# Two-layer trunk on eight cores: the last token tile of the first two gate and up pieces goes behind the other four, and the tables are loaded twelve weights later

## What was changed

Within the first group of each layer the order of piece and tile becomes: tiles 0 to 3 of piece 0, tiles 0 to 3 of piece 1, tile 4 of both, then the other five pieces as before. TensorE, ScalarE and VectorE follow this order. The last tile's norm sum and root stand in front of tile 2 of piece 0, and its scalings are cut in two halves, behind the products of tiles 2 and 3. The block of table and cache loads in GpSimd's queue comes twelve weights later, in front of the first down weight.

```diff
+TABLES_LATER = 12
...
+def hidden_order(gi):
+    grp = FF_GROUPS[gi]
+    if gi:
+        return [(jj, ti) for jj in range(len(grp)) for ti in range(NTL)]
+    out = [(jj, ti) for jj in range(2) for ti in range(NTL - 1)] + [(0, NTL - 1), (1, NTL - 1)]
+    return out + [(jj, ti) for jj in range(2, len(grp)) for ti in range(NTL)]
+
+
+LATE_SUMS = (0, 2)
+LATE_ROOT = (0, 2)
+LATE_SCALE = [(0, 2), (0, 3)]
...
             for gi, grp in enumerate(FF_GROUPS):
-                for jj, j in enumerate(grp):
-                    for ti, (c0, c1) in enumerate(tiles):
-                        n = c1 - c0
-                        if ti == NTL - 1 and j == 0:
-                            norm_sums(*late_norm)
...
+                for jj, ti in hidden_order(gi):
+                    j = grp[jj]
+                    c0, c1 = tiles[ti]
+                    n = c1 - c0
+                    if gi == 0 and (jj, ti) == LATE_SUMS:
+                        norm_sums(*late_norm)
...
-                for j in grp:
-                    for ti in range(NTL):
-                        if ti == NTL - 1 and j == 0:
-                            norm_root(*late_norm)
-                        silu(l, j, ti, SG_NO[l, j, ti])
+                for jj, ti in hidden_order(gi):
+                    if gi == 0 and (jj, ti) == LATE_ROOT:
+                        norm_root(*late_norm)
+                    silu(l, grp[jj], ti, SG_NO[l, grp[jj], ti])
...
-    SG_AT = [(l, j, ti) for l in range(2) for j in range(NFF) for ti in range(NTL)]
+    SG_AT = [(l, FF_GROUPS[gi][jj], ti) for l in range(2) for gi in range(3) for jj, ti in hidden_order(gi)]
...
-                        if ti == NTL - 1 and j == 0:
-                            norm_scale(*late_norm)
...
+                    e.tensor_tensor(out=SB[:, jj, c0:c1], in0=SG[:, SG_NO[l, j, ti] % 3, 0:n],
+                                    in1=ps[:, bank["up", l, j, ti], 0:n],
+                                    op=ALU.mult).then_inc(*done("prod", l, j, ti))
+                    if gi == 0 and (jj, ti) in LATE_SCALE:
+                        q = LATE_SCALE.index((jj, ti))
+                        norm_scale(*late_norm, ks=range(4 * q, 4 * q + 4))
...
-            if n == N_CONV_IN + NW + 2:
+            if n == N_CONV_IN + NW + 2 + TABLES_LATER:
```

More of the change, by code:

```diff
@@ L453, in ffn @@
             for gi, grp in enumerate(FF_GROUPS):
-                for jj, j in enumerate(grp):
-                    for ti, (c0, c1) in enumerate(tiles):
-                        n = c1 - c0
-                        if ti == NTL - 1 and j == 0:
-                            norm_sums(*late_norm)
[L459 to L467, removed]
+                for jj, ti in hidden_order(gi):
[4 more added lines that the diff above has]
+                        norm_sums(*late_norm)
+                    bg, bu = take(("silu", l, j, ti)), take(("prod", l, j, ti))
+                    bank["gate", l, j, ti], bank["up", l, j, ti] = bg, bu
+                    for kind, b in (("gate", bg), ("up", bu)):
+                        w = weight(kind, l, j)
+                        for k in range(NCH):
+                            pe.wait_ge(*at("norm_out", ni, norm_tile(ni, ti), k))
+                            mm = e.matmul(ps[:, b, 0:n], lhsT=w[:, k, :], rhs=H[:, k, c0:c1],
+                                          start=k == 0, stop=k == NCH - 1)
+                        mm.then_inc(*done(kind + "_ps", l, j, ti))
                 ng = len(grp)
@@ L892, in ffn @@
             for gi, grp in enumerate(FF_GROUPS):
-                for jj, j in enumerate(grp):
-                    for ti, (c0, c1) in enumerate(tiles):
-                        n = c1 - c0
-                        if ti == NTL - 1 and j == 0:
-                            norm_scale(*late_norm)
[L898 to L904, removed]
+                for jj, ti in hidden_order(gi):
+                    j = grp[jj]
+                    c0, c1 = tiles[ti]
+                    n = c1 - c0
+                    if gi > 0:
+                        dve.wait_ge(*at("down_ps", l, gi - 1, NCH - 1, ti))
+                    dve.wait_ge(*at("silu", l, j, ti))
+                    dve.wait_ge(*at("up_ps", l, j, ti))
+                    e.tensor_tensor(out=SB[:, jj, c0:c1], in0=SG[:, SG_NO[l, j, ti] % 3, 0:n],
[4 more added lines that the diff above has]
+                        norm_scale(*late_norm, ks=range(4 * q, 4 * q + 4))
                 before = (mixer, NCH - 1, NTO - 1 if l else NTL - 1) if gi == 0 else ("down_add", l, gi - 1, NCH - 1, NTL - 1)
```

## The computation

```python
def rms_norm(x, g):
    xf = x.astype(jnp.float32)
    y = xf * lax.rsqrt(jnp.mean(xf * xf, axis=-1, keepdims=True) + EPS)
    return (y * g.astype(jnp.float32)).astype(x.dtype)

def swiglu(x, w_gate, w_up, w_down):
    return (jax.nn.silu(x @ w_gate) * (x @ w_up)) @ w_down

def trunk(x, ...):
    for i in range(DEPTH):                       # DEPTH = 2, D_MODEL = 1024, D_FF = 2816
        h = rms_norm(x, g_mix[i])
        y = conv_mixer(h, ...) if i % 2 == 0 else swa_prompt(h, ...) or swa_sample(h, ...)
        x = x + y
        x = x + swiglu(rms_norm(x, g_ffn[i]), w_gate[i], w_up[i], w_down[i])
    return rms_norm(x, g_final), ...
```

## The kernel as it stood

| what | us |
|---|---|
| median of 3 runs (lowest to highest) | 1513.54 (1513.01 to 1515.11) |
| the profiled execution's own time | 1511.11 |
| span of the profiled core in the trace | 1509.6 |
| TensorE matmul busy | 1446.1 (96%) |
| VectorE busy | 650.9 (43%) |
| ScalarE busy | 430.9 (29%) |
| gate and up matmuls (L465), busy | 654.4 |
| TensorE idle in front of them, put down to the scaling (L857) | 7.4 |
| down matmuls (L445), busy | 387.2 |

### Its profile

One profiled execution on the slowest core, in us unless ns is written; L12 is line 12 of the kernel. 1 busy time (PEld: TensorE's weight loads), 2 busy tenths in 40 slices (PEclk: granted clock), 3 DMA queues, 4 the chain that ended last, 5 costly groups with the idle time before them and its releaser, 6 DMA issues.

```text
span 1509.6 us, 22882 instructions; the slowest of 8 cores (1505.6 to 1509.6 us)
## 1 busy us (share of the span) xinstructions
PE 1446.1 (96%) x8114; PEld 749.5 (50%) x8114; DVE 650.9 (43%) x1126; ACT 430.9 (29%) x776; POOL 147.9 (10%) x277
## 2 busy tenths in 40 slices
PE   3899999989999999999999999988999999999996
PEld 1345555545555555555556444454555555555553
DVE  1766556722242124322277477762224222422257
ACT  3522223421101110011245678852110111011143
POOL 1000000110000000000001222220000000000000
PEclk9999999999999999999999999999999999999998
DMA  9349322561221212212104988873122222222124
GB/s 202 103 60 146 49 32 29 49 92 27 37 40 31 41 25 41 42 29 42 29 1 72 143 134 134 131 117 48 29 42 43 36 33 38 43 36 40 31 64 181
DMA packets 64076, 95.95 MB, mean 64 GB/s; under 512 B 17088, under 2 KB 33984, under 8 KB 63936
## 3 DMA queue, kind: packets, MB, share of 16 engines
q0 software_dynamic: 47744, 70.96, 31.9%
q1 hardware_dynamic: 16224, 23.54, 6.5%
HBM read 153.16 MB, written 14.30 MB: 111 GB/s over the span
## 4 chain that ended last, share of the span: by engine, by line
PE 91%; DVE 3%; issue 2%; ACT 2%; DMA 1%; SPq 1%; DVEq 0%; ACTq 0%
PE ps L465 43%; PE ps L445 25%; PE ps L428 11%; PE ps L553 7%; DVE H L857 2%; PE ps L615 1%; PE ps L406 1%; PE ps L620 1%; PE ps L580 1%; DMA X<-xT 1%; PE ps L402 1%; PE ps L521 0%; SPq L1114 0%; ACT REC L822 0%; DVE YST L857 0%
## 5 line engine op out<-in xcount | busy, mean ns | idle before, releaser
L465 PE MATMUL ps<-H,WR 128*128 128x448 bf16 (+1 forms) x3520 | 654.4, 347 | 8.0 <-DVE H L857 7.4
L465 PEld LDWEIGHTS ps<-H,WR 128*128 128x128 bf16 x3520 | 340.6, 97 | 320.6 <-issue 14.8
L445 PE MATMUL ps<-SB,WR 128*128 128x448 bf16 (+1 forms) x2080 | 387.2, 347 | 0.0
L902 DVE TENSOR_TENSOR SB<-SG,ps 128x448 bf16<-128x448 f32 (+1 forms) x220 | 133.7, 608 | 510.1 <-PE ps L465 508.5
L715 ACT ACTIVATE SG<-ps 128x448 f32<-128x448 f32 (+1 forms) x220 | 117.3, 533 | 722.0 <-PE ps L465 722.0
L445 PEld LDWEIGHTS ps<-SB,WR 128*128 128x128 bf16 x2080 | 200.8, 97 | 183.5
L1103 POOL DMA_DIRECT2D WR<-wp x266 | 140.7, 530 | 1273.9 <-PE ps L465 602.1
L888 DVE TENSOR_TENSOR X<-X,ps 128x448 f32<-128x448 f32 (+1 forms) x280 | 169.7, 608 | 161.3 <-PE ps L445 160.8
L428 PE MATMUL ps<-H,WR 128*128 128x448 bf16 (+1 forms) x960 | 192.6, 358 | 8.2 <-DVE H L857 7.6
L428 PEld LDWEIGHTS ps<-H,WR 128*128 128x128 bf16 x960 | 93.5, 98 | 106.2 <-issue 22.1
L685 ACT ACTIVATE SQ<-X 128x448 bf16<-128x448 f32 (+2 forms) x160 | 85.5, 566 | 118.4 <-DVE X L888 79.2
(11 more groups left out here) (84 smaller groups left out, 469.0 us busy)
## 6 DMA issues: line engine op xcount, KB each, us to landing
WR<-wp POOLq DMA_DIRECT2D x234, 256.0 KB, 5.3
X<-xT SPq DMA_DIRECT2D x8, 896.0 KB, 19.9
WR<-wp POOLq DMA_DIRECT2D x32, 224.0 KB, 4.1
yT<-YST SPq DMA_DIRECT2D x4, 1792.0 KB, 6.4
Bscr<-REP SPq DMA_DIRECT2D x1, 3072.0 KB, 35.8
X<-xT SPq DMA_DIRECT2D x8, 225.0 KB, 11.0
yT<-YST SPq DMA_DIRECT2D x4, 320.0 KB, 5.3
TB<-Bscr POOLq DMA_DIRECT2D x2, 512.0 KB, 12.6
```

The lines of the kernel that those rows point to most:

```text
L445: mm = e.matmul(ps[:, b, 0:n], lhsT=w[:, k, :], rhs=src[:, k, c0:c1], start=k == 0, stop=k == npl - 1)
L465: mm = e.matmul(ps[:, b, 0:n], lhsT=w[:, k, :], rhs=H[:, k, c0:c1], start=k == 0, stop=k == NCH - 1)
L902: e.tensor_tensor(out=SB[:, jj, c0:c1], in0=SG[:, SG_NO[l, j, ti] % 3, 0:n], in1=ps[:, bank["up", l, j, ti], 0:n], op=ALU.mult).then_inc(* ...
```

## Forecast, written ahead of the run

TensorE was taken to set the time where the change acts. The gain was 7.7 - 1.7 + 6.6 = 12.6 us, less a little for a slow stretch, giving 1501.5 us, range 1499.5 to 1504.5.

## Measured

The edit saved 1.0% of the run time.

The changed kernel took 1498.01 us (median of 4, 1497.06 to 1499.17) where the kernel before took 1513.54: a ratio of 0.990, 95% interval 0.9888 to 0.9913, so 13.2 to 17.0 us less.

What follows compares the result with a forecast made beforehand.

Steps and rivals of the forecast that it cites:

- both waits: TensorE's stops before the fifth token tile of the first gate and up piece: 7.7 us lost in layer 0, 6.6 in layer 1.
- one wait comes back in layer 0: At the up bank of piece 1, tile 1: root and scalings take 10.6 us against 9.1 of matmuls, about 1.7 us wait.
- the moved table block: 18 us of loads after twelve more weights, ahead of down weights not needed for over 40 us: should cost nothing.
- the second piece's weights: Needed some 11 us sooner in the feed-forward; before, they queued behind the tables until 305.05.
- The feared starving of the down pieces: Strongest way to slower: table block in the feed-forward layer delays down pieces 18.6 us, about 1520 us; chance of slower 0.03.
- layer 0's loss: Tile 3 to tile 4 of the first piece: 11.45 us against 3.03 undisturbed and about 0.76 for the sum, some 7.7 lost.
- a little: Unsized deduction from the 12.6 us gain, for a slow stretch after layer 0's bank wait.

## Afterwards

### Why the prediction had the cause and missed the size

The main cause of the gain: in the kernel before, the last token tile's norm sum stood directly in front of the tile that needs it, so TensorE waited for the root and the first scaling (3.5 us in layer 0, 3.3 in layer 1), was then fed one matmul per scaling (0.60 us each in layer 0, 0.47 in layer 1), and ran part of what followed at half its clock. The change puts six tiles of matmuls between them. The stretch from the first gate to the first down matmul fell from 114.97 to 108.36 us in layer 0 and from 107.32 to 100.61 in layer 1 (means of eight cores), and the rest of the spans stayed at 1285.5 us. These 13.3 us are most of the 15.5 between the medians, 1513.54 and 1498.01. With the new order and the late tables kept but the sum put back directly in front of its tile, the stretches were 114.8 and 108.5 us and the time that of before (ratio 1.0007, 0.9997 to 1.0018).

- **The forecast said that both waits go, because 18 us of matmuls then stand between the sum and its tile.** Right. Less distance gave less: with the sum moved two tiles ahead in the old order, and the tables not moved, the gain was 2.9 to 7.3 us. The last tile was still fed by the scalings, the clock still fell behind it, and the two slowest cores waited 3.0 and 3.4 us for weights. The old place of the sum with only its tile moved back, four tiles away, was not run.
- **The forecast said that one wait comes back in layer 0, about 1.7 us for the PSUM bank that the root keeps until the eighth scaling.** Right in the cause: there was a wait of 1.50 us, and with the root in SBUF instead the stretch fell from 108.36 to 106.69 us, 1.67 us. The size was luck in part: the terms given, 10.6 us of chain less 9.1 us of matmuls, make 1.5 us and not 1.7.
- **The forecast said that the moved table block costs nothing, and that the second piece's weights need the move.** Right. With the tables left early, the same order waited 2.7 us on one core and 9.4 on another for those weights, and only 3.5 to 8.3 us were gained. The feared starving of the down pieces did not happen: the block ends 40 us before the first down matmul. Moving the tables alone shortened neither stretch.
- **The forecast put layer 0's loss at 7.7 us, out of a sum of 12.6 us.** This term was mis-sized. It was read on one core, the slowest, and there it fits: 114.35 - 106.69 = 7.66 us. But that core had the smallest loss of all eight; the others lost up to 8.75 us, and the mean is 8.3. The difference is the slow clock, as the wait itself was the same 3.52 us: on the slowest core 10 us behind the norm sum ran at a mean clock of 0.67; on core 3 13 us ran at 0.61. So the two stretches give 6.6 + 6.7 = 13.3 us, not 12.6.
- **The forecast took off "a little", some 0.6 us, for a slow stretch behind the bank wait.** There was none: that place runs at 1.00 of the clock.
- **The forecast took a loss read in one profiled execution off the median of other executions.** This is the largest part of the miss, and its cause stays open. The profiled execution of the kernel before took 1511.11 us, 2.4 less than the median of 1513.54 and less than every other execution of that kernel on record; that of the changed kernel took 1498.03, its median. So the two profiled executions are 13.1 us apart, close to the 13.3 us of the two stretches, and the other 2.4 us lie in executions without a trace. The clocks on record point to a longer time at the slow clock: on the slowest core the mean granted clock was 0.990 in the profiled execution of before, and 0.9884 in the mean of 11 others on one chip. An estimate from these two, 0.0016 of 1510 us, is 2.4 us, if TensorE sets the time there. Where in the execution that time lies is not shown. The spread between the cores is part of it: over these 11 and 8 of the changed kernel the mean span fell by 14.1 us (1508.3 to 1494.2) and the slowest core's lead over it from 2.8 to 1.8 us. But the lead does not follow the stretches: it was 2.0 us with only the tables moved, and 2.8 us with the new order and the sum late, both with long stretches.

The three sizes make up the miss of 3.5 us (15.5 measured, 12.0 forecast): 0.7 us in the two stretches, 0.6 us taken off for nothing, and 2.2 us beyond what the traces show. With the first two set right the forecast would have been 1500.2 us, inside the range that ended at 1499.5 us. The interval of the measured gain, 13.2 to 17.0 us, only just takes in the 13.3 us of the stretches.

### What to carry to other kernels

Where a serial chain (reduction, root, scaling) ends in the operand of the bottleneck engine, place other work between its first link and its consumer, and count the links to see how much work it takes; then look for what that distance holds: here a PSUM bank for 1.67 us, and weights that are wanted earlier than the queue brings them. The distance is what pays: the new order with the sum still directly in front of its tile gave nothing, and the sum two tiles ahead in the old order, with weights coming late on some cores, about a third. Read such a loss on all cores before it is summed, since the slow clock behind it differs from core to core, and compare the profiled execution's own time with the median from which the loss is taken.

### What the runs showed of the hardware

- The granted clock fell to its half without a long gap: with the sum moved early in the old order, one matmul per scaling for some 4 us and no idle above 0.77 us, the next 3 us ran at 0.51. A whole wait of 1.50 us between busy stretches cost no clock (1.00).
- A load of ScalarE's function table cost its 1.28 us and no more: in the changed kernel the load began at 303.06, 0.02 us behind the activation before it, and the silu followed at 304.35.
- With the root in SBUF and so no wait of TensorE, layer 0's stretch of over 100 us agreed to 0.01 us between the eight cores (106.69 to 106.70).
